# The experts of a hybrid decoder layer: the down product wholly in rounded passes, operations on ScalarE and VectorE merged and put in another order

## The chip, the cores and the metric

The kernel runs on one NeuronCore of a Trainium2 chip. The metric is the device time of one execution in microseconds, the median of several runs. PE is TensorE's matmul, PEld its weight load, DVE is VectorE, ACT is ScalarE, POOL is GpSimd and SP is SyncE, which here only issues DMAs.

## The reference

One layer on 1024 tokens of 1024 features, in float32: adaptive norm, an input projection into three mixers (differential attention, RWKV-7, chunked gMLP), an output projection, and then a mixture of 64 experts, of which each token takes 8. The change touches only the experts:

```python
def expert_block(args):
    tok, e = args
    xb = xt[tok]
    hb = jax.nn.silu(xb @ w1[e]) * (xb @ w3[e])
    return hb @ w2[e]
...
routed = jnp.zeros_like(xt).at[row_tok].add((yb.reshape(P, D) * row_w[:, None]).astype(xt.dtype))
shared = (jax.nn.silu(xt @ ws1) * (xt @ ws3)) @ ws2
return (routed + shared).reshape(Bn, S, D)
```

xt holds the 1024 normalised tokens, w1[e] and w3[e] are 1024 x 256, w2[e] is 256 x 1024. The tolerance of the output needs nearly float32 products.

## The kernel before

The experts run as a software pipeline over blocks of 128 rows. The 64 experts have one to three blocks each, 95 in all; the loop runs over 24 turns of four blocks. A table `tab` in SBUF, made by the router, holds for each block its expert and its weight slot; engines read an entry into a register (`entry`, line 2327, a TENSOR_LOAD in the lists below) and index with it.

A product in nearly float32 is made of three passes in the rounded type f32r. Each operand is split into a rounded high part (a copy on ScalarE into f32r) and a low part (VectorE: operand minus high, again f32r); the product is high x high + low x high + high x low, accumulated in PSUM. A matmul in plain float32 needs no split and is slower on PE. Before, the up product (w1 and w3, 24 matmuls of 512 columns, line 2546) was wholly rounded; of the down product the first half of the contraction (128 of 256) ran in plain float32 (line 2568, two matmuls that the trace records as four), the second half in six rounded ones (line 2572).

For block b, in order, each engine does:

- **PE** (`tensor`): two transposes of the activation of b (line 2559), up of b+1, eight transposes of the rows of b+2 (line 2538), down of b.
- **ACT** (`scalar`): cast of the second half of the transposed activation (actT_high, 2415), two casts of 512 for the high part of w2's second half (2419), two casts of 1024 for half of w1/w3 of b+2 (`split`, 2411), silu of b+1 (2423), x copy of b+2 (two casts of 512 out of PSUM, 2404 and 2405), the other two casts of 1024 for b+3, and last the copy of down's output to SBUF (y copy, two of 512, 2446 and 2447).
- **DVE** (`vector`): a copy of the first half of the transposed activation for the float32 matmuls (into `upper`, 2503), the copies of the scatter and gather indices (2506, 2463), two low parts of w1/w3 (1024 each, 2470), actT_low (2476), two low parts of w2 (512 each, 2479), two more of w1/w3, the activation product silu(h1) * slot weight * h3 (`activate`, 2491), two of x low (2484, 2485), and the copy of the slot weight (slot_w, 2486).
- **POOL** (`gpsimd`): an indirect gather of the rows of b+4 (2377), an indirect scatter-add of y to DRAM (2393), which waits until the one before has landed.
- **SP** (`sync`): weights of an expert, 3 MB, into one of four slots. w1/w3 may be loaded over when their low parts are made (semaphore w_low), w2 when the down matmuls of the slot's last block are over (dn_mm).

Semaphores tie the engines together block by block: x_mm (x transposes done), x_copied, w_high and w_low (split), x_low, up_mm, silu_done, act_ready, at_mm (act transposes done), d_high and d_low (w2's parts), dn_mm, y_ready, y_free (a y buffer is scattered), xw_ready (slot weight). PE's `up` waits for w_low and x_low of its block at the start. Each engine executes in order, so a wait holds up whatever is behind it on that engine.

## Time and profile before

| | us |
|---|---|
| median of 3 runs | 1925.63 (1923.64 to 1930.85) |
| span of the profiled execution | 1924.1 |
| PE busy in the span | 1746.1 |
| DVE busy | 1410.6 |
| ACT busy | 1137.8 |
| POOL busy | 465.8 |

The profiled execution's span lies 1.5 us under the median. The page's busy shares average over stages that differ; the experts' stage, from about 930 to 1896 us, is read by stretches and by the timeline of single blocks. In a timeline a row gives start, length, the instruction, and in brackets how long its engine was idle before it and what ended that. Rows overlap, as an engine takes the next instruction a little before one ends.

### The profile page before, as it was taken

Reading aid. Unit: us, or ns where it says so; the run is one execution under the profiler, and the core shown is the slowest. Engines: PE = TensorE matmul, PEld = TensorE weight load, DVE = VectorE, ACT = ScalarE, POOL = GpSimd, SP = SyncE. Lnnn points to the kernel's source line nnn. Section 1 sums busy time; section 2 is a strip of 40 time slices with the busy share of each in tenths; the row PEclk is TensorE's granted clock in tenths of the full one; section 3 lists DMA queues with packets and bytes.
Section 4 is the critical chain, followed back from the end, with each engine's and each line's share of the span. In section 5 each row is a group of like instructions: output and inputs, shape, how many; then the busy total and the mean of one; then the engine's idle time right before and its main releaser. Section 6 shows DMA issues by size and latency. Waiting matters only on the chain. (4 is left out here: it accounts for less than half of the span.)

```text
span 1924.1 us, 38146 instructions
## 1 busy us (share of the span) xinstructions
PE 1746.1 (91%) x10357; PEld 1353.5 (70%) x10358; DVE 1410.6 (73%) x2642; ACT 1137.8 (59%) x2188; POOL 465.8 (24%) x361
## 2 busy tenths in 40 slices
PE   3998999777599978998699999999999999999994
PEld 2787887555378756776577777777777677777773
DVE  6587651588478756666488888888888788888887
ACT  4411221477466543343477777777777677777776
POOL 0011100000022201336233333332333223333231
PEclk8999999999699978999799999999999999999997
DMA  9267610300200162428789978899888999899975
GB/s 358 82 197 208 199 53 28 130 16 17 93 6 8 33 232 77 111 79 173 243 266 294 298 220 277 252 311 332 266 260 292 315 302 284 259 285 300 316 233 194
DMA packets 132525, 380.04 MB, mean 198 GB/s; under 512 B 27365, under 2 KB 39998, under 8 KB 130380
## 3 DMA queue, kind: packets, MB, share of 16 engines
q1 hardware_dynamic: 97276, 288.36, 43.0%
q0 software_dynamic: 35168, 90.60, 19.5%
q8 instruction: 50, 0.82, 0.2%
q14 instruction: 31, 0.25, 0.0%
HBM read 333.82 MB, written 82.13 MB: 216 GB/s over the span
## 5 line engine op out<-in xcount | busy, mean ns | idle before, releaser
L2470 DVE TENSOR_TENSOR w_low<-w_experts,w_high 128x1024 fp32r<-128x1024 f32 x388 | 457.1, 1219 | 91.6 <-issue 63.4
L2411 ACT CAST w_high<-w_experts 128x1024 fp32r x390 | 390.0, 1049 | 94.8 <-issue 80.4
L2393 POOL DMA_INDIRECT acc<-y_rows,scatter_idx x96 | 185.0, 1927 | 604.8 <-DMA acc<-y_rows,scatter_idx 363.6
L2546 PE MATMUL rbank<-w_high,xT_high 128*128 128x512 f32 x776 | 314.7, 406 | 8.5 <-DVE xT_low L2485 8.5
L2546 PE MATMUL rbank<-w_high,xT_low 128*128 128x512 f32 x776 | 308.4, 397 | 0.0
L2546 PE MATMUL rbank<-w_low,xT_high 128*128 128x512 f32 x776 | 305.6, 394 | 0.0
L2568 PE MATMUL rbank<-w_experts,upper 128*128 x384 | 180.8, 593 | 1.9 <-DVE actT_low L2476 1.9
L2546 PEld LDWEIGHTS rbank<-w_high,xT_high 128*128 128x128 f32 x776 | 147.6, 190 | 40.2 <-DVE xT_low L2485 8.1
L2546 PEld LDWEIGHTS rbank<-w_high,xT_low 128*128 128x128 f32 x776 | 146.8, 189 | 33.4
L2546 PEld LDWEIGHTS rbank<-w_low,xT_high 128*128 128x128 f32 x776 | 147.4, 190 | 31.0
L2377 POOL DMA_INDIRECT gathered<-h,idx x96 | 137.5, 1432 | 44.5 <-issue 27.1
L2419 ACT CAST w_high<-w_experts 128x512 fp32r x192 | 110.3, 626 | 25.2 <-issue 22.5
L2479 DVE TENSOR_TENSOR w_low<-w_experts,w_high 128x512 fp32r<-128x512 f32 x192 | 123.2, 682 | 0.2
L2572 PE MATMUL rbank<-w_high,actT_high 128*128 128x512 f32 x192 | 113.9, 593 | 0.0
L2538 PEld LDWEIGHTS rbank<-ident,gathered 128*128 128x128 f32 x784 | 103.3, 192 | 11.1 <-DMA gathered<-h,idx 2.9
L1722 POOL DMA_INDIRECT lists<-ids,list_dest x64 | 70.0, 1094 | 165.3 <-DVE list_dest L1982 148.2
L525 PE MATMUL pbank<-w_in_high,hT_high 128*128 128x512 f32 x256 | 104.7, 409 | 2.2 <-DVE w_in_low L354 1.9
L2538 PE MATMUL rbank<-ident,gathered 128*128 128x128 f32 x784 | 104.0, 276 | 2.6 <-DMA gathered<-h,idx 2.6
L525 PE MATMUL pbank<-w_in_low,hT_high 128*128 128x512 f32 x256 | 102.3, 399 | 0.0
L525 PE MATMUL pbank<-w_in_high,hT_low 128*128 128x512 f32 x256 | 102.0, 398 | 0.0
L2568 PEld LDWEIGHTS rbank<-w_experts,upper 128*128 128x128 f32 x384 | 65.7, 191 | 48.0 <-issue 48.0
L932 POOL TENSOR_TENSOR r_k<-p_mixed,k 128x256 f32<-128x256 f32 x8 | 6.0, 747 | 341.3 <-DVE operands L1190 341.3
(445 smaller groups left out, 3611.7 us busy)
## 6 DMA issues: line engine op xcount, KB each, us to landing
w_experts<-in_exp_w SPq DMA_DIRECT2D x384, 512.0 KB
qT<-in_w_ada POOLq DMA_DIRECT2D x16, 1024.0 KB, 6.0
w_raw<-in_w_in SPq DMA_DIRECT2D x24, 512.0 KB, 6.8
w_ada<-in_w_ada SPq DMA_DIRECT2D x16, 512.0 KB, 15.1
p_mixed<-mixed SPq DMA_DIRECT2D x8, 512.0 KB, 8.4
w_out<-in_w_out SPq DMA_DIRECT2D x1, 4096.0 KB, 12.5
x_kept<-x SPq DMA_DIRECT2D x8, 512.0 KB
acc_tile<-acc SPq DMA_DIRECT2D x8, 512.0 KB, 7.1
```

The costliest lines, as they stand in the source:

```text
L525: q = mm(bank[u % RING][:], lhs, rhs, start=(k == 0 and i == 0), stop=(k == KC - 1 and i == 2))
L1722: pool.indirect_dma_start(flat, bass.IndirectOffsetOnAxis(ap=w.dest[:, n:n + 1], axis=0), ids[:, t:t + 1], None).then_inc(lists_out[t % 2] ...
L2377: pool.indirect_dma_start(xg[j][:], None, dr["h2"], bass.IndirectOffsetOnAxis(ap=idx[j][:], axis=0), bounds_check=S - 1, oob_is_err=False) ...
L2393: pool.indirect_dma_start(dr["acc"], bass.IndirectOffsetOnAxis(ap=sidx[j][:], axis=0), y[j % 2][:], None, bounds_check=S - 1, oob_is_err=F ...
L2411: act.copy(w13_s[par][0][:, which, k], w13[:, bass.ds(w, 1), which, k].squeeze(1)).then_inc(w_high, 1)
L2419: act.copy(w2_s[half][0], w2[:, bass.ds(w, 1), 1, half * BANK:(half + 1) * BANK].squeeze(1)).then_inc(d_high, 1)
L2470: dve.tensor_tensor(w13_s[par][1][:, which, k], w13[:, bass.ds(w, 1), which, k].squeeze(1), w13_s[par][0][:, which, k], ALU.subtract).then ...
L2479: dve.tensor_tensor(w2_s[half][1], w2[:, bass.ds(w, 1), 1, half * BANK:(half + 1) * BANK].squeeze(1), w2_s[half][0], ALU.subtract).then_in ...
L2538: q = pe.transpose(ps_x[k // 4][:, (k % 4) * P:(k % 4 + 1) * P], xg[j][:, 0:D].rearrange("p (c k) -> p k c", k=KC)[:, k, :], ident[:])
L2546: q = pe.matmul(ps_h[:].rearrange("p (a n) -> p a n", a=2), xT[a][:, k, :], w13_s[par][z][:, :, k, :], start=(k == 0 and m == 0), stop=(k ...
L2568: pe.matmul(ps_y[n][:], aT[:], w2[:, bass.ds(w, 1), 0, n * BANK:(n + 1) * BANK].squeeze(1), start=True, stop=False)
L2572: q = pe.matmul(ps_y[n][:], aT_s[a][:], w2_s[n][z], start=False, stop=(m == 2))
```

## The change

**Down.** The whole contraction is now in rounded form: `down` runs three passes of four matmuls (line 2564 of after): high x high, activation low x weight high, activation high x weight low, with waits on y_ready and d_high ahead, on aT_ready ahead of the second pass and on d_low ahead of the third. The `upper` copy and PE's reads of the table go away.

**Up.** The same 24 matmuls stand as three passes of eight (high x high, weight low, x low) in place of three interleaved ones, with the waits ahead of the pass that needs them: x_copied and w_high, then w_low, then x_low.

**ScalarE.** Merged operations: x copy is one of 1024 over two banks, a half of `split` one cast of 2048, actT_high one of 256, w2's high part one of 2048 (all of w2), the y copy one of 1024. The y copy of b−1 stands at the head of block b, before its down operands; one more follows the loop. The slot weight's copy moves here from VectorE, behind x copy, with a read of the block's expert in front of it.

**VectorE.** Merged operations: half of w1/w3's low part 2048, w2's 2048, actT_low 256, x low 1024; one copy makes both indices (`idx` has two columns, scatter and gather). The order is: low part of the first half of w1/w3, act low, indices, w2's low part, second half of w1/w3, activate, x low.

**SyncE** waits for d_low in place of dn_mm before it loads over a w2 slot. **Addresses** move, the eight PSUM banks become one tensor, `tab` one flat row, and the DMA scratch for dynamic descriptors is set to 8192.

```diff
@@ def scalar(act)
-        def x_copy(n):
+        def x_copy(n, j):
             act.wait_ge(x_mm, n + 1)
-            act.copy(xT[0][:, 0:4, :], ps_x[0][:].rearrange("p (k n) -> p k n", k=4))
-            act.copy(xT[0][:, 4:8, :], ps_x[1][:].rearrange("p (k n) -> p k n", k=4)).then_inc(x_copied, 1)
+            act.copy(xT[0][:], k8(ps_x)).then_inc(x_copied, 1)
+            act.copy(wslot[j][:], xg[j][:, bass.ds(expert_of(act, n) + D, 1)]).then_inc(xw_ready, 1)
...
-            for which, k in pieces:
-                act.copy(w13_s[par][0][:, which, k], w13[:, bass.ds(w, 1), which, k].squeeze(1)).then_inc(w_high, 1)
+            for a in which:
+                act.copy(w13_s[par][0][:, a], w13[:, bass.ds(w, 1), a].squeeze(1)).then_inc(w_high, 2)
...
             act.wait_ge(at_mm, n + 1)
-            act.copy(aT_s[0][:], ps_a[1][:, 0:P]).then_inc(aT_high, 1)
+            act.copy(aT_s[0][:], ps_a).then_inc(aT_high, 1)
...
             act.wait_ge(w2_ready, e + 1)
-            for half in range(2):
-                act.copy(w2_s[half][0], w2[:, bass.ds(w, 1), 1, half * BANK:(half + 1) * BANK].squeeze(1)).then_inc(d_high, 1)
+            act.wait_ge(dn_mm, n + 1)
+            act.copy(w2_s[0][:], w2[:, bass.ds(w, 1)].squeeze(1)).then_inc(d_high, 1)
...
+        def y_copy(n, j):
+            act.wait_ge(y_free, n + 3)
+            act.wait_ge(dn_mm, n + 2)
+            act.copy(y[j % 2][:].rearrange("p (b n) -> p b n", b=2), ps_y).then_inc(y_ready, 1)
...
+                    y_copy(b - 1, (j + 3) % 4)
                     down_operands(b)
-                    split(b + 2, j % 2, PIECES[2:])
+                    split(b + 2, j % 2, range(1, 2))
                     act.wait_ge(act_ready, b + 1)
                     silu(b + 1)
-                    x_copy(b + 2)
-                    split(b + 3, (j + 1) % 2, PIECES[:2])
-                    act.wait_ge(y_free, b + 3)
-                    act.wait_ge(dn_mm, b + 2)
-                    act.copy(y[j % 2][:, 0:BANK], ps_y[0][:])
-                    act.copy(y[j % 2][:, BANK:], ps_y[1][:]).then_inc(y_ready, 1)
+                    x_copy(b + 2, (j + 2) % 4)
+                    split(b + 3, (j + 1) % 2, range(1))
+        y_copy((nb + 3) // 4 * 4 - 1, 3)
@@ def vector(dve)
-                    dve.wait_ge(at_mm, b + 1)
-                    dve.wait_ge(dn_mm, b + 1)
-                    dve.tensor_copy(aT[:], ps_a[0][:, 0:P])
-                    dve.wait_ge(y_free, b + 1)
-                    dve.wait_ge(idx_ready, b + 1)
-                    step.then(dve.tensor_copy(sidx[j][:], idx[j][:]))
-                    index(b + 4, j)
-                    split_rest(b + 2, j % 2, (0, 1))
+                    split_rest(b + 2, j % 2, range(1))
+                    act_rest(b)
+                    indices(i, j)
                     down_rest(b)
-                    split_rest(b + 2, j % 2, (2, 3))
+                    split_rest(b + 2, j % 2, range(1, 2))
                     activate(b + 1, (j + 1) % 4)
-                    x_rest(b + 2, (j + 2) % 4)
-                step.restart()
+                    x_rest(b + 2)
@@ def tensor(pe)
         def up(n, par):
+            pe.wait_ge(x_copied, n + 1)
+            pe.wait_ge(w_high, n * 4 + 4)
+            up_pass(n, par, 0, 0)
             pe.wait_ge(w_low, n * 4 + 4)
+            up_pass(n, par, 0, 1)
             pe.wait_ge(x_low, n + 1)
-            for k in range(KC):
-                for m, (a, z) in enumerate(PASSES):
...
+            up_pass(n, par, 1, 0).then_inc(up_mm, 1)
...
+        def down(n):
+            pe.wait_ge(y_ready, n + 1)
+            pe.wait_ge(d_high, n + 1)
+            down_pass(0, 0)
+            pe.wait_ge(aT_ready, n + 1)
+            down_pass(1, 0)
+            pe.wait_ge(d_low, n + 1)
+            down_pass(0, 1).then_inc(dn_mm, 1)
...
-                    e, w = entry(pe, 0, b, E - 1), entry(pe, 1, b, SLOTS - 1)
-                    pe.wait_ge(w2_ready, e + 1)
-                    pe.wait_ge(aT_ready, b + 1)
-                    pe.wait_ge(y_ready, b + 1)
-                    for n in range(2):
-                        pe.matmul(ps_y[n][:], aT[:], w2[:, bass.ds(w, 1), 0, n * BANK:(n + 1) * BANK].squeeze(1), start=True, stop=False)
...
+                    down(b)
@@ def sync(sp)
-                sp.wait_ge(dn_mm, sp.value_load(tab[0:1, 2, bass.ds(after, 1)], min_val=1, max_val=BLOCKS) + 1)
+                sp.wait_ge(d_low, sp.value_load(tab[0:1, bass.ds(after + ENDS, 1)], min_val=1, max_val=BLOCKS))
```

On PE, from the x transposes (from ident and gathered) to the next act transposes (ident and act), this stands in a block before; w_experts is the raw weight slot, ISA and REGISTER_ALU are waits and register work:

```order
L2538 MATMUL rbank<-ident,gathered_4438 128x128 x8
L2327 REGISTER_ALU
L2327 TENSOR_LOAD tab
...
L2568 MATMUL rbank<-w_experts,upper 128x512
L2568 ISA
L2568 MATMUL rbank<-w_experts,upper 128x512
L2570 ISA
L2572 MATMUL rbank<-w_high_7985,actT_high 128x512
L2572 MATMUL rbank<-w_low,actT_high 128x512
L2572 MATMUL rbank<-w_high_7985,actT_low 128x512
...
L2559 MATMUL rbank<-ident,act 128x128 x2
```

and this in after:

```order
L2564 MATMUL rbank<-w_high,actT_high 128x512 x4
L2564 MATMUL rbank<-w_high,actT_low 128x512 x4
L2564 MATMUL rbank<-w_low,actT_high 128x512 x4
L2578 MATMUL rbank<-ident,act 128x128 x2
```

The two float32 matmuls on the raw weight and the table reads are gone; low parts of w2 come last.

On ACT, from the silu (ACTIVATE) and x copy (xT_high) to the y copy, this stands in a block before; w_high is here the high part of w1/w3, in two buffers that alternate:

```order
L2423 ACTIVATE act<-rbank 128x256
L2403 REGISTER_ALU
L2404 CAST xT_high<-rbank 128x512
L2405 CAST xT_high<-rbank 128x512
L2327 ISA
L2327 TENSOR_LOAD tab
L2327 ISA x3
L2327 TENSOR_LOAD tab
...
L2411 COPY w_high_7992<-w_experts 128x1024
L2411 ISA
L2411 COPY w_high_7992<-w_experts 128x1024
L2446 COPY y_rows_7994<-rbank 128x512
```

and this in after, from x copy on:

```order
L2406 CAST xT_high<-rbank 128x1024
L2327 TENSOR_LOAD tab
L2327 ISA x2
L2407 ISA
L2407 COPY slot_w_7998<-gathered_4438 128x1
L2327 ISA
L2327 TENSOR_LOAD tab
L2327 ISA x2
L2330 ISA
L2330 TENSOR_LOAD tab
...
L2413 COPY w_high_7991<-w_experts 128x2048
L2430 COPY y_rows_7993<-rbank 128x1024
```

A third read of the table and the slot weight's copy stand between x copy and the cast; the y copy keeps its place behind that cast.

## Rows read from the trace of the kernel before

**Rows 1.** The page, parts 1 and 2: engines' busy time; granted clock in 40 slices.

```profile
span 1924.1 us, 38146 instructions
PE 1746.1 (91%) x10357; PEld 1353.5 (70%) x10358; DVE 1410.6 (73%) x2642; ACT 1137.8 (59%) x2188; POOL 465.8 (24%) x361
PEclk8999999999699978999799999999999999999997
```

**Rows 2.** One line's instructions, L2411: first and last start, its waits (us, times).

```profile
L2411 ACT CAST w_high<-w_experts x390: 1035/1049/1092, 930.1 to 1896.2; 128x1024 fp32r x195
...
  SPq L2345: 14.4, 5
```

**Rows 3.** Busy time by stretch; behind POOL the granted clock, DMA share, GB/s.

```profile
1100.00:1200.00 100.00, 99.64 (x447) 76.33 (x446) 83.60 (x144) 77.53 (x122) 38.46 (x22) 1.00 0.82 254
1500.00:1600.00 100.00, 95.38 (x424) 72.28 (x424) 81.11 (x136) 75.59 (x121) 27.59 (x19) 1.00 0.93 313
1700.00:1800.00 100.00, 99.65 (x449) 76.71 (x448) 82.92 (x141) 78.55 (x124) 33.37 (x20) 1.00 0.96 308
```

**Rows 4.** The timeline of PE, forms apart: down of a block and the act transposes.

```profile
1415.52 1.88 PE L2568 MATMUL rbank<-w_experts,upper 128*128 x4
...
1417.47 0.40 PE L2572 MATMUL rbank<-w_low,actT_high 128*128 128x512 f32 x1
...
1418.40 0.40 PE L2572 MATMUL rbank<-w_high,actT_low 128*128 128x512 f32 x1
1418.64 0.39 PE L2559 MATMUL rbank<-ident,act 128*128 128x128 f32 x2
```

**Rows 5.** The page, part 5: groups; busy us, mean ns of one, idle before.

```profile
L2470 DVE TENSOR_TENSOR w_low<-w_experts,w_high 128x1024 fp32r<-128x1024 f32 x388 | 457.1, 1219 | 91.6 <-issue 63.4
L2411 ACT CAST w_high<-w_experts 128x1024 fp32r x390 | 390.0, 1049 | 94.8 <-issue 80.4
...
L2419 ACT CAST w_high<-w_experts 128x512 fp32r x192 | 110.3, 626 | 25.2 <-issue 22.5
L2479 DVE TENSOR_TENSOR w_low<-w_experts,w_high 128x512 fp32r<-128x512 f32 x192 | 123.2, 682 | 0.2
```

**Rows 6.** The timeline of DVE in the same block.

```profile
1413.13 1.28 DVE L2479 TENSOR_TENSOR w_low<-w_experts,w_high 128x512 fp32r<-128x512 f32 x2
...
1416.61 0.47 DVE L2491 SCALAR_TENSOR_TENSOR act<-act,slot_w,rbank 128x256 f32<-128x256 f32 x1
```

**Rows 7.** The timeline of ACT over two blocks, with their x copies and w13 casts.

```profile
1405.90 0.58 ACT L2404 CAST xT_high<-rbank 128x512 fp32r<-128x512 f32 x1 [0.45 <-PE rbank L2538]
...
1408.13 2.00 ACT L2411 CAST w_high<-w_experts 128x1024 fp32r x2 [1.15 <-issue]
1410.03 0.57 ACT L2446 COPY y_rows<-rbank 128x512 f32<-128x512 f32 x1
...
1411.14 1.16 ACT L2419 CAST w_high<-w_experts 128x512 fp32r x2
1412.18 2.01 ACT L2411 CAST w_high<-w_experts 128x1024 fp32r x2
...
1415.72 0.59 ACT L2404 CAST xT_high<-rbank 128x512 fp32r<-128x512 f32 x1 [0.45 <-PE rbank L2538]
...
1417.20 2.00 ACT L2411 CAST w_high<-w_experts 128x1024 fp32r x2 [0.41 <-issue]
```

**Rows 8.** The timeline of POOL over the same two blocks: the gathers.

```profile
1406.10 1.40 POOL L2377 DMA_INDIRECT gathered<-h,idx  x1 [0.30 <-issue]
...
1414.79 1.66 POOL L2377 DMA_INDIRECT gathered<-h,idx  x1 [0.30 <-issue]
```

**Rows 9.** The timelines of POOL and ACT in a loaded stretch.

```profile
1601.27 1.60 POOL L2393 DMA_INDIRECT acc<-y_rows,scatter_idx  x1 [6.59 <-DMA acc<-y_rows,scatter_idx]
...
1612.74 2.03 POOL L2393 DMA_INDIRECT acc<-y_rows,scatter_idx  x1 [8.25 <-DMA acc<-y_rows,scatter_idx]
...
1611.94 0.59 ACT L2446 COPY y_rows<-rbank 128x512 f32<-128x512 f32 x1 [1.23 <-POOLq L2392]
```

More of the change, by code:

```diff
@@ L1591, in norm_route_experts @@
         cleared = keep["spent"]
-        bank = [ctx.enter_context(nc.psum_tensor(f"rbank{n}", [P, BANK], F32)) for n in range(8)]
+        banks = ctx.enter_context(nc.psum_tensor("rbank", [P, 8, BANK], F32))
+        bank = [banks[:, n, :] for n in range(8)]
         ident, upper, w_out, seen, tab, lists = (keep[n] for n in ("ident", "upper", "w_out", "seen", "tab", "list_ids"))
@@ L2282, in experts @@
     xg01, xg23 = XG_AT[0], XG_AT[2]
-    w2_low = at("w2_low", [P, 2, BANK], xg01 + 2 * row, F32R)
-    w2_high = [at(f"w2_high{n}", [P, BANK], xg01 + 2 * row + (2 + n) * BANK * 4, F32R) for n in range(2)]
+    w2_s = [keep["w2_high"], at("w2_low", [P, FC, D], xg01 + 2 * row, F32R)]
     sg = at("act", [P, F], xg01 + 2 * row + 4 * BANK * 4)
@@ L2293, in experts @@
     assert half1 + 5 * D * 4 <= xg23
-    aT_s = [at("actT_high", [P, P], W_OUT_AT + 8 * D * 4, F32R), at("actT_low", [P, P], small, F32R)]
-    wslot = [at(f"slot_w{j}", [P, 1], small + P * 4 + j * 32) for j in range(4)]
-    sidx = [at(f"scatter_idx{j}", [P, 1], small + P * 4 + (4 + j) * 32, I32) for j in range(4)]
-    assert small + P * 4 + 8 * 32 <= W_OUT_AT and W_OUT_AT + 8 * D * 4 + P * 4 <= 224 * 1024
-    aT = keep["upper"]
-    w2_s = [[w2_high[n][:], w2_low[:, n]] for n in range(2)]
-    PASSES = ((0, 0), (0, 1), (1, 0))
-    PIECES = [(which, slice(half * KC // 2, (half + 1) * KC // 2)) for which in range(2) for half in range(2)]
-    bank = keep["rbank"]
-    ps_x, ps_y, ps_h, ps_a = bank[0:2], bank[2:4], bank[4], bank[5:5 + FC]
+    aT_s = [at("actT_high", [P, FC, P], w13_at + 8 * D * 4, F32R), keep["actT_low"]]
+    wslot = [at(f"slot_w{j}", [P, 1], small + j * 32) for j in range(4)]
+    assert small + 4 * 32 <= w13_at and w13_at + 8 * D * 4 + FC * P * 4 < 224 * 1024
+    banks = keep["rbank"]
+    k8 = lambda x: x.rearrange("p b (k n) -> p (b k) n", k=KC // 2)
+    ps_x, ps_y, ps_h = banks[:, 0:2, :], banks[:, 2:4, :], banks[:, 4, :]
+    ps_a = banks[:, 5, 0:FC * P].rearrange("p (k n) -> p k n", k=FC)
+    list_turns = lists[:, 0:NB // 4 * 4].rearrange("p (n c) -> p c n", c=4)
     held = sem("held")
     w13_in, w2_in = keep["w13_in"], keep["w2_in"]
-    w13_ready, w2_ready, dve_step = sem("w13_ready"), sem("w2_ready"), sem("e_dve_step")
+    w13_ready, w2_ready = sem("w13_ready"), sem("w2_ready")
     w_high, w_low, x_low = sem("w_high"), sem("w_low"), sem("x_low")
-    aT_high, d_high, d_low = sem("aT_high"), sem("w2_high"), sem("w2_low")
+    aT_high, d_high, d_low = sem("aT_high"), sem("d_high"), sem("d_low")
     xg_in, idx_ready = keep["xg_in"], keep["idx_ready"]
@@ L2457, in vector @@
     def vector(dve):
-        step = Steps(dve, dve_step)
         dve.wait_ge(tab_done, 1)
         nb = n_blocks(dve)
-        def index(n, j):
-            dve.tensor_copy(idx[j][:], lists[:, bass.ds(n, 1)]).then_inc(idx_ready, 1)
-        def split_rest(n, par, pieces):
-            w = entry(dve, 1, n, SLOTS - 1)
-            for m in pieces:
-                which, k = PIECES[m]
-                dve.wait_ge(w_high, n * 4 + m + 1)
-                dve.tensor_tensor(w13_s[par][1][:, which, k], w13[:, bass.ds(w, 1), which, k].squeeze(1),
-                                  w13_s[par][0][:, which, k], ALU.subtract).then_inc(w_low, 1)
@@ L2473, in down_rest @@
-        def down_rest(n):
-            w = entry(dve, 1, n, SLOTS - 1)
-            dve.wait_ge(aT_high, n + 1)
-            dve.tensor_tensor(aT_s[1][:], ps_a[1][:, 0:P], aT_s[0][:], ALU.subtract).then_inc(aT_ready, 1)
-            for half in range(2):
-                dve.wait_ge(d_high, n * 2 + half + 1)
-                dve.tensor_tensor(w2_s[half][1], w2[:, bass.ds(w, 1), 1, half * BANK:(half + 1) * BANK].squeeze(1), w2_s[half][0],
-                                  ALU.subtract).then_inc(d_low, 1)
@@ L2482, in x_rest, with indices, split_rest @@
-        def x_rest(n, j):
+        def indices(i, j):
+            dve.wait_ge(y_free, i * 4 + j + 1)
+            dve.tensor_copy(idx[j][:], list_turns[:, j, bass.ds(i, 2)]).then_inc(idx_ready, 1)
+        def split_rest(n, par, which):
+            w = slot_of(dve, n)
+            for a in which:
+                dve.wait_ge(w_high, n * 4 + 2 * a + 2)
+                dve.tensor_tensor(w13_s[par][1][:, a], w13[:, bass.ds(w, 1), a].squeeze(1), w13_s[par][0][:, a],
+                                  ALU.subtract).then_inc(w_low, 2)
@@ L2639, in build @@
         sb = lambda n, s: ctx.enter_context(nc.sbuf_tensor(n, s, F32))
-        keep = {"spent": [], "ident": sb("ident", [P, P]), "upper": sb("upper", [P, P]), "eps": sb("eps", [P, 4])}
+        w2_high = ctx.enter_context(nc.sbuf_tensor("w2_high", [P, FC, D], F32R))
+        keep = {"spent": [], "w2_high": w2_high, "ident": sb("ident", [P, P])}
+        keep["upper_at"] = nc.sbuf_base
+        keep["upper"] = sb("upper", [P, P])
+        keep["eps"] = sb("eps", [P, 4])
         with ExitStack() as qkv:
```

108 lines of the change are left out of this document (62 added, 46 removed).

## The prediction

> **What bounds the kernel now.** I read the page's busy times and slices first: PE is busy 91% of the span, and the clock row stands at 9 from the 21st slice of 48.1 us to the last but one [rows 1]. The change touches the experts, which fill the time from 930.1 to 1896.2 [rows 2]. The table of stretches says what limits there: between 1100 and 1200 PE is busy 99.64 of 100 us at a granted clock of 1.00 (2.4 GHz, the upper of its two levels), DVE 83.60, ACT 77.53, DMA 0.82 [rows 3]. So PE sets the pace, and removed matmul time counts in full until something else is late. By 1700 the DMA share is 0.96 with PE still at 99.65 [rows 3]: transport is the nearest to it there.
>
> What is late next is read from the timelines of one block. A block lasts 9.8 us on PE. The act transposes of a block stand at 1418.64 [rows 4], and DVE's activate, which they need, ran from 1416.61 to 1417.08 [rows 6]: done 1.56 us before it was asked for. That 1.56 us is the whole slack of the path through ScalarE and VectorE, and the question of this change is whether it lasts.
>
> **The change, part by part.**
>
> *Down in rounded form.* The first half now runs from 1415.52 to 1417.24 (the f32r steps from 1417.47 to 1418.40 are four of .233, and one step back from 1417.47 is 1417.24) = 1.72 us. The other half is six matmuls, 1417.24 to 1418.64 = 1.40 [rows 4]. Twelve f32r matmuls take 2.80 in place of 3.12. Saved: .33 us in 96 blocks (two w2 casts of each, x192 [rows 5]) = **−31.7 us**, as long as PE sets the pace. Up keeps its 24 matmuls in another order, at the same spacing: nothing. Its x_low wait comes 16 matmuls later, a slack that PE has no use for. PE's two table reads before down go away; they lay under the x transposes: nothing. Down now waits on one more operand at its start (w2_high whole) and d_low only before its last four; behind these waits PE holds the act transposes and the next up.
>
> *ScalarE.* Casting the whole of w2 is one cast of 2048 where two of 512 took 1.04 (1411.14 to 1412.18) [rows 7]. A cast of 512 has 626 ns, one of 1024 1049 [rows 5], so 423 per 512 more, and 2048 takes 1049 + 2 x 423 = 1.90. The pair of 1024 takes 1.90 from start to the next start (1408.13 to 1410.03) [rows 7]; merged, 1.90 less the .1 by which the next one starts early = 1.80. x copy and y copy gain .05 each. Added is the slot_w copy with a table read in front of it, between x copy and the w13 cast. Busy time rises by some .7 us a block, of 9.45 at PE's new pace: 77.5% becomes 88%, no bound by itself, but the order of its steps is one.
>
> *VectorE.* It loses the upper copy, one index copy and slot_w (.29 + .15 + .15, short), and gains w2's other half: 1219 for 1024 and 682 for 512 [rows 5] make 1219 + 2 x 537 = 2.29 for 2048, handed on .08 early = 2.21. Two of 512 take 1.28 now, so w2 costs .95 more, and the two w13 rests .07 less each. About 8.5 of 9.45 us: 90%, not yet the bound.
>
> *The path through both.* From x copy's start to the act transposes two blocks on PE gives: 1405.90 [rows 7] is block b+2's, its own act transposes are those after 1418.64, at 1418.64 [rows 4], 12.74 us; two downs less .66 = **12.08** allowed. What the path takes in the new order: x copy start to the w13 cast is 1.48 with two table reads (1415.72 to 1417.20) [rows 7], .74 a read, so with a third 2.2; first w13 cast 1.80; y copy and act cast 1.2 (1.11 now, 1410.03 to 1411.14 [rows 7], .1 for the doubled act); w2 cast 1.90; hand-over .1; VectorE's w2 rest 2.21; second w13 rest 2.21; activate .47 [rows 6]; hand-over .06. Sum **12.15**. Before, the half w2 was cast by 1412.30 [rows 7] and taken up at 1413.13 [rows 6], behind the first w13 rests and off this path; now it is cast at 7.1 of the 12.15, when VectorE (first rest from 4.1, 2.21, act rest and indices) is through at about 7.0. So the slack of 1.56 is gone, and the path is .07, say .1, too long: .1 in each of 48 pairs = **+4 us**. Bounds: the third read is hidden under x copy (0 in place of .7: no cost) or has all of the .74 and a copy of .15 not overlapped (12.3, +11).
>
> The Trainium skill speaks here against my .1 a pair ("VectorE: DVE Perf Modes", section "The TRN2 errata — SBUF-src ops pay a fixed extra latency per instruction"): a ScalarE operation from SBUF pays 224 cycles once per instruction, "a single large tile pays it once", which is 187 ns at its 1.2 GHz for each pair merged, where the rows give .10. By the page the path would be some .26 shorter by estimate, and the +4 would be zero.
>
> *Slow table reads.* In 25 of the 96 blocks the w13 cast starts some .85 later after x copy than in the others: 1405.90 to 1408.13 is 2.23, 1415.72 to 1417.20 is 1.48 [rows 7]. In the first GpSimd was building the gather at 1406.10 to 1407.50, across the reads; in the second it ended at 1416.45, before them [rows 8]. Today these .85 fit in the slack of 1.56 and cost nothing. With no slack left each one costs; three reads in a row catch the gather more often, about a third of 96 blocks, 32; where two neighbours are hit the second costs nothing, since PE is late already: 20 x .8 = **+16 us**. Bounds: nothing (if the reads run ahead), and 48 x .85 = 41 (every pair hit).
>
> *Transport.* SP frees a w2 slot at VectorE's w2 rest, no longer after down: some 3 us earlier per expert, which helps. ScalarE waited for weights 5 times for 14.4 us in all [rows 2]; this stays within 3 us of itself. The scatter-adds follow each other at 1601.27 and 1612.74, 11.5 us apart, each waiting for the one before, and ScalarE's y copy at 1611.94 waited 1.23 for that [rows 9]. That is slower than the 9.8 of a block, and a faster PE meets it sooner: in a run of nine or so such blocks .33 x 9 = 3 is given back, and a little at the weights: **+4 us**; bounds 0 and 20 (all of the gain in the stretches at 0.93 to 0.96).
>
> *The rest.* Moved addresses, the flat table, one PSUM tensor for all banks and the smaller descriptor scratch move no instruction in these stages: nothing. The scratch is unshown in the trace; if it made GpSimd wait for space, that wait would stand in front of gather or scatter, and GpSimd is idle two thirds of the time (33.37 of 100 us [rows 3]).
>
> Sum: −31.7 + 4 + 16 + 4 = −7.7. Against the span of 1924.1 [rows 1] this is 1916.4; the median of the runs, 1925.63, lies 1.5 above it: **1918**.
>
> **Rivals.**
> A, PE stays the pace: the path ends before PE asks, since the reads run under x copy or the merged operations are shorter than the rows say; then slow reads fall into slack again. For it: steady 1.56 us today. Against: the sum above. −31.7 + 10 for transport and a few slow reads = 1924.1 − 21.7 + 1.5 = 1904. The page's fixed cost points this way without reaching it.
> S, slower: the table reads are slow in nearly every pair. The gather follows the scatter, and the scatter waits for the landing of the one before; if that locks onto the phase of x copy, ScalarE's three reads meet it each time. Price .85 in 48 pairs = 41, + 4 + 4 − 31.7 = +17: 1943; it decides from some 40 of the 48 pairs on. For it: two of the three engines in it have a fixed order. Against: 25 of 96 today, at the same triggers.
> N, the gain is not there: transport sets the pace where DMA is at 0.93 or more, and gives back 20 of 31.7, with the path's 4 and half of the slow reads: −31.7 + 20 + 4 + 8 = 0: 1925, from 1921 to 1930. For it: scatters 11.5 apart. Against: PE at 99.65 in the fullest stretch.
>
> **How the numbers follow.** Forecast .51 (1909 to 1927: path between 0 and +11, reads between 8 and 24), A .24 (1898 to 1909), N .12, S .13. A measurement of this kernel can tell about 0.5% from no change, 9.6 us: faster is under 1916.0, slower over 1935.3. Of the forecast's .51 some .21 lies under 1916, with A's .24 this is .45 faster; .13 slower; .42 the same. The range leaves out the lower part of A and most of S: 1900 to 1935.
>
> **What would show it.** Down as three rows of 2.8 us in all instead of 3.12: the first step. If PE's share of a quiet stretch falls below 98% with waits of the act transposes on activate, the path has become the pace, as I say; if it stays at 99.6, A. Table reads: gaps from x copy to the w13 cast of 2.2 and, in a third of blocks, 3; if they are 1.5 the third read was hidden. Waits of y copy on the scatter, in sum over 10 us, would be N. The prediction is wrong if the path is off by .3 either way: 48 x .3 is 14 us, more than the gain I leave.

## The result and the profile after

Before 1924.92 us and after 1929.95, medians of 18 runs each (1916.27 to 1930.85, and 1924.49 to 1940.05). The ratio is 1.0033 with an interval of 1.002 to 1.0047: the change makes the kernel slower by about a third of a per cent. The time lies in the stated range of 1900 to 1935, but outside the 1909 to 1927 of the main case, and on the other side of before than the forecast of 1918.

The page of after, parts 1 and 5, with the groups that answer to [rows 1] and [rows 5]:

```profile
span 1929.1 us, 35025 instructions
PE 1724.3 (89%) x10549; PEld 1377.9 (71%) x10549; DVE 1459.4 (76%) x1964; ACT 1188.9 (62%) x1802; POOL 522.9 (27%) x361
...
L2474 DVE TENSOR_TENSOR w_low<-w_experts,w_high 128x2048 fp32r<-128x2048 f32 x194 | 443.6, 2287 | 50.7 <-ACT w_high L2413 43.5
L2413 ACT CAST w_high<-w_experts 128x2048 fp32r x195 | 372.0, 1908 | 86.4 <-issue 82.1
L2396 POOL DMA_INDIRECT acc<-y_rows,idx x96 | 205.0, 2136 | 561.8 <-DMA acc<-y_rows,idx 434.1
...
L2380 POOL DMA_INDIRECT gathered<-h,idx x96 | 172.8, 1800 | 46.1 <-issue 26.2
```

PE has 21.8 us less to do than in [rows 1], and the span is longer. VectorE's and ScalarE's merged operations last what was forecast (2287 against 2290, 1908 against 1900). What nobody touched moved too: GpSimd's scatter-adds went from 1927 ns to 2136 and its gathers from 1432 to 1800. On the page of before these two groups read:

```profile
L2393 POOL DMA_INDIRECT acc<-y_rows,scatter_idx x96 | 185.0, 1927 | 604.8 <-DMA acc<-y_rows,scatter_idx 363.6
...
L2377 POOL DMA_INDIRECT gathered<-h,idx x96 | 137.5, 1432 | 44.5 <-issue 27.1
```

The length of such an instruction on GpSimd is called building below: it is the time in which GpSimd prepares the DMA, whose data then land later.

Busy time by stretch, the columns of [rows 3]:

```profile
1100.00:1200.00 100.00, 99.31 (x479) 81.46 (x478) 90.58 (x74) 84.31 (x83) 37.26 (x21) 1.00 0.84 261
...
1300.00:1400.00 100.00, 94.27 (x447) 75.73 (x445) 85.46 (x70) 80.42 (x77) 40.73 (x20) 1.00 0.89 280
...
1500.00:1600.00 100.00, 92.83 (x438) 73.47 (x436) 82.75 (x65) 78.42 (x78) 35.57 (x19) 1.00 0.92 300
...
1700.00:1800.00 100.00, 96.54 (x460) 78.37 (x460) 87.11 (x71) 81.55 (x81) 34.70 (x18) 1.00 0.95 310
```

The granted clock is 1.00, the upper level of 2.4 GHz, in all four, as before. In the quiet stretch from 1100 PE still sets the pace. In the later ones PE, VectorE and ScalarE all have gaps at once: something else sets it.

The table of waits of after, from 970 to 1895 (us, times, longest); POOLq is GpSimd's sequencer, which tells that a y buffer is free:

```profile
POOL acc L2396 <- DMA acc<-y_rows,idx: 434.1, 71, 9.7
...
ACT y_rows L2430 <- POOLq L2395: 47.0, 30, 3.8
```

and of line 2578, PE's act transposes, over the whole execution, what ended their idle time (us, times; matmul and weight load are counted apart, so one wait can stand in it twice):

```profile
  DVE act L2493: 92.0, 106
```

ScalarE's y copy waited 30 times, 47.0 us, for a free y buffer; before it was once, for the 1.23 of [rows 9]:

```profile
ACT y_rows L2446 <- POOLq L2392: 1.2, 1, 1.2
```

One such chain in after, in the timelines of POOL, ACT, DVE and PE in turn:

```profile
1282.11 1.59 POOL L2396 DMA_INDIRECT acc<-y_rows,idx  x1 [5.28 <-DMA acc<-y_rows,idx]
...
1294.14 1.60 POOL L2396 DMA_INDIRECT acc<-y_rows,idx  x1 [9.11 <-DMA acc<-y_rows,idx]
...
1293.42 1.02 ACT L2430 COPY y_rows<-rbank 128x1024 f32<-128x1024 f32 x1 [3.84 <-POOLq L2395]
...
1296.98 2.29 DVE L2484 TENSOR_TENSOR w_low<-w_experts,w_high 128x2048 fp32r<-128x2048 f32 x1 [1.74 <-ACT w_high L2421]
...
1301.92 0.50 PE L2578 MATMUL rbank<-ident,act 128*128 128x128 f32 x2 [1.39 <-DVE act L2493]
```

Read downwards: the scatter-add of 1282.11 lands some 11 us later, since the next one, which waits for it, starts at 1294.14. It holds a y buffer until then, so ScalarE stands still for 3.84 us ahead of the y copy. Behind that copy on ScalarE's queue stand the act cast and the w2 cast; VectorE waits for the w2 cast 1.74, and PE for VectorE 1.39.

In the quiet stretch the same path looks like this (PE; ACT; DVE; PE):

```profile
1146.47 1.17 PE L2564 MATMUL rbank<-w_high,actT_high 128*128 128x512 f32 x4
1147.48 1.10 PE L2564 MATMUL rbank<-w_high,actT_low 128*128 128x512 f32 x4
1148.42 1.10 PE L2564 MATMUL rbank<-w_low,actT_high 128*128 128x512 f32 x4
1149.36 0.40 PE L2578 MATMUL rbank<-ident,act 128*128 128x128 f32 x2
...
1146.76 1.01 ACT L2406 CAST xT_high<-rbank 128x1024 fp32r<-128x1024 f32 x1 [0.45 <-PE rbank L2534]
1147.66 0.19 ACT L2407 COPY slot_w<-gathered 128x1 f32 x1
1148.80 1.91 ACT L2413 CAST w_high<-w_experts 128x2048 fp32r x1 [0.94 <-issue]
...
1158.26 0.48 DVE L2493 SCALAR_TENSOR_TENSOR act<-act,slot_w,rbank 128x256 f32<-128x256 f32 x1
...
1158.80 0.50 PE L2578 MATMUL rbank<-ident,act 128*128 128x128 f32 x2
```

Down lasts 2.89 here (1146.47 to 1149.36), against 3.12 in [rows 4]. From x copy's start (1146.76) to the act transposes two blocks on (1158.80) it is 12.04, and activate ends .06 ahead of them (1158.74): the slack of 1.56 of [rows 6] is used up to the last.

**Where the time went.** Mean distances between the act transposes of neighbouring blocks, from all their rows in the timeline of PE, third block on (93 distances): 9.90 before and 10.055 after, +14.4 us. The entry into the stage takes some of it back: between the transpose of the list rows (923.72 before, 918.01 after) and the third block's act transposes (965.4, 954.5) there are 5.2 us less. Another 5.7 come from the time ahead of the list rows. They can't be put down to the change, since executions scatter by more: e1_drop below, the same kernel as after up to there, reaches its list rows at 927.43. The end is 1.5 longer. 14.4 − 5.2 − 5.7 + 1.5 = 5.0, the difference of the two spans.

The 5.2 of the entry are for the most part one wait and the clock behind it. PE before, first, and after:

```profile
941.41 0.50 PE L2559 MATMUL rbank<-ident,act 128*128 128x128 f32 x2 [1.43 <-DVE act L2491]
943.18 0.79 PE L2546 MATMUL rbank<-w_high,xT_high 128*128 128x512 f32 x1 [1.27 <-DVE xT_low L2485]
...
934.86 2.11 PE L2548 MATMUL rbank<-w_high,xT_high 128*128 128x512 f32 x8
```

and busy time over the second up of each (the granted clock stands behind POOL):

```profile
943.20:949.20 6.00, 6.00 (x14) 4.74 (x15) 5.05 (x9) 3.69 (x6) 2.04 (x1) 0.50 0.98 369
...
934.90:940.40 5.50, 5.50 (x24) 4.56 (x25) 4.25 (x5) 5.50 (x5) 0.00 (x0) 1.00 1.00 386
```

Before, PE waited 1.43 us for activate and then 1.27 for x low, and the granted clock fell to .50, the lower level of 1.2 GHz: 14 matmuls in 6.00 us where after has 24 in 5.50. The second up took 8.40 us (943.18 to 951.58) against 5.59 (934.86 to 940.45), 2.8 of the 5.2, and started 1.3 later behind the act transposes. The profiles of e3_scratch, e5_merged and e9_before_split, whose up is that of before, show the same fall there; after and the kernels made from it show none.

With 9.45 as the floor of a block after, the 93 blocks lie some 56 us over it: 43.8 in the 33 blocks in which the y copy waited, 7.0 in 13 others with a late table read, 5.6 in the 47 that remain, of which 1.7 are one block (from 1601) with the clock at .50. Before lay over its floor too, 12.0 us over 9.77. 56 less 12.0, and less 93 x .32 for the lower floor, gives the +14.4.

### The profile page after: what moved, and what is told of

It reads as the page before. It is cut to its first block and busy times, and to the rows that moved or that the text cites. A ratio compares the mean times of both kernels' runs of the same rounds, so it can differ in the third digit from the quotient of the medians.

```text
span 1929.1 us, 35025 instructions
## 1 busy us (share of the span) xinstructions
PE 1724.3 (89%) x10549; PEld 1377.9 (71%) x10549; DVE 1459.4 (76%) x1964; ACT 1188.9 (62%) x1802; POOL 522.9 (27%) x361
## 5 line engine op out<-in xcount | busy, mean ns | idle before, releaser
L2474 DVE TENSOR_TENSOR w_low<-w_experts,w_high 128x2048 fp32r<-128x2048 f32 x194 | 443.6, 2287 | 50.7 <-ACT w_high L2413 43.5
L2413 ACT CAST w_high<-w_experts 128x2048 fp32r x195 | 372.0, 1908 | 86.4 <-issue 82.1
L2396 POOL DMA_INDIRECT acc<-y_rows,idx x96 | 205.0, 2136 | 561.8 <-DMA acc<-y_rows,idx 434.1
L2484 DVE TENSOR_TENSOR w_low<-w_experts,w_high 128x2048 fp32r<-128x2048 f32 x96 | 220.1, 2293 | 65.1 <-ACT w_high L2421 63.3
L2548 PE MATMUL rbank<-w_high,xT_high 128*128 128x512 f32 x776 | 207.2, 409 | 1.1 <-issue 1.1
L2548 PE MATMUL rbank<-w_low,xT_high 128*128 128x512 f32 x776 | 195.6, 394 | 0.0
L2548 PE MATMUL rbank<-w_high,xT_low 128*128 128x512 f32 x776 | 194.6, 393 | 0.0
L2421 ACT CAST w_high<-w_experts 128x2048 fp32r x96 | 183.9, 1915 | 8.5 <-issue 8.0
L2488 DVE TENSOR_TENSOR xT_low<-rbank,xT_high 128x1024 fp32r<-128x1024 f32 x98 | 119.1, 1216 | 5.8 <-ACT xT_high L2406 5.8
L2406 ACT CAST xT_high<-rbank 128x1024 fp32r<-128x1024 f32 x98 | 99.5, 1015 | 33.7 <-PE rbank L2534 33.5
L2564 PE MATMUL rbank<-w_low,actT_high 128*128 128x512 f32 x384 | 105.6, 397 | 1.5 <-DVE w_low L2484 1.5
L2564 PE MATMUL rbank<-w_high,actT_low 128*128 128x512 f32 x384 | 104.9, 395 | 0.0
```

The lines of the kernel that those rows point to most:

```text
L2396: pool.indirect_dma_start(dr["acc"], bass.IndirectOffsetOnAxis(ap=idx[j][:, 0:1], axis=0), y[j % 2][:], None, bounds_check=S - 1, oob_is_e ...
L2406: act.copy(xT[0][:], k8(ps_x)).then_inc(x_copied, 1)
L2413: act.copy(w13_s[par][0][:, a], w13[:, bass.ds(w, 1), a].squeeze(1)).then_inc(w_high, 2)
L2421: act.copy(w2_s[0][:], w2[:, bass.ds(w, 1)].squeeze(1)).then_inc(d_high, 1)
L2474: dve.tensor_tensor(w13_s[par][1][:, a], w13[:, bass.ds(w, 1), a].squeeze(1), w13_s[par][0][:, a], ALU.subtract).then_inc(w_low, 2)
L2484: dve.tensor_tensor(w2_s[1][:], w2[:, bass.ds(w, 1)].squeeze(1), w2_s[0][:], ALU.subtract).then_inc(d_low, 1)
```

## The experiments

Two theories were set against each other first. "Scatter": the chain of scatter-adds, each waiting for the landing of the one before, has become the pace. "Path": the longer path through ScalarE and VectorE has, and the y copy's waits only lie inside it. Under the first theory there were two causes to tell apart: "held" (GpSimd's building of descriptors is held up by VectorE's longer operations) and "load" (shorter blocks and earlier weight loads press on the DMA engines).

**e1_drop: the changed kernel, its scatter-adds dropped.**

```diff
-                                            bounds_check=S - 1, oob_is_err=False, compute_op=ALU.add).then_inc(y_out, 16)
+                                            bounds_check=0, oob_is_err=False, compute_op=ALU.add).then_inc(y_out, 16)
```

> The changed kernel with the scatter-add's bound lowered so that all rows but that of token 0 are left out: GpSimd still builds the descriptors and waits for them in turn, but almost nothing is written (the routed part of the output is missing). Theory 'scatter' (the chain of scatter-adds sets the pace of the changed kernel, through the y copy's waits of 47.0 us for a free y buffer): these waits fall to under 5 us and the time by about the 43.8 us that the blocks with such a wait are over 9.45: 1883 to 1895. Rival 'path' (PE's 92 us of waits for activate come from the longer path through ScalarE and VectorE and the y copy's waits only lie inside them): 1915 or more, with the waits for activate still at 70 or more.

Measured: 1890.48, ratio 0.9806 (0.9746 to 0.9865). PE's waits for activate and a stretch:

```profile
PEld rbank L2578 <- DVE act L2493: 15.5, 47, 0.4
```

```profile
1300.00:1400.00 100.00, 100.00 (x481) 82.31 (x480) 91.41 (x74) 85.96 (x84) 43.95 (x22) 1.00 0.67 232
```

No y copy waits are left, PE is busy all the time between 1300 and 1400, and blocks take 9.54 on average. "Scatter" stands, "path" falls: what remains of it are 15.5 us in waits of .4 at most. Nor does a single block have a late table read here.

**e2_halves: the changed kernel, VectorE's low parts in halves again.**

```diff
-                dve.tensor_tensor(w13_s[par][1][:, a], w13[:, bass.ds(w, 1), a].squeeze(1), w13_s[par][0][:, a],
-                                  ALU.subtract).then_inc(w_low, 2)
+                for h in range(2):
+                    k = slice(h * KC // 2, (h + 1) * KC // 2)
+                    dve.tensor_tensor(w13_s[par][1][:, a, k], w13[:, bass.ds(w, 1), a, k].squeeze(1), w13_s[par][0][:, a, k],
+                                      ALU.subtract).then_inc(w_low, 1)
...
-            dve.tensor_tensor(w2_s[1][:], w2[:, bass.ds(w, 1)].squeeze(1), w2_s[0][:], ALU.subtract).then_inc(d_low, 1)
+            dve.tensor_tensor(w2_s[1][:, 0], w2[:, bass.ds(w, 1), 0].squeeze(1), w2_s[0][:, 0], ALU.subtract)
+            dve.tensor_tensor(w2_s[1][:, 1], w2[:, bass.ds(w, 1), 1].squeeze(1), w2_s[0][:, 1], ALU.subtract).then_inc(d_low, 1)
```

> The changed kernel with VectorE's three low parts of 2048 each cut in two of 1024 again, nothing else. Theory 'held' (GpSimd cannot build descriptors while VectorE is inside one of these subtractions, so that longer ones lengthen the gather from 1432 to 1800 ns and the scatter from 1927 to 2136, and with them the scatter chain): gather back at 1.40 to 1.50 us, scatter at 1.90 to 2.00, the y copy's waits down from 47 to 20 to 35; VectorE pays some .24 us a block, of which .16 a pair of blocks lies on the path (8 us): 1918 to 1928. Rival 'load' (the chain is slow because faster blocks and earlier weight loads press on the DMA engines; building has no part): waits of 40 to 50 and a time of 1930 to 1940.

**e5_merged: the reverse, the kernel before with that merging alone** (line 2470 as one subtraction of 2048).

```diff
...
-                dve.wait_ge(w_high, n * 4 + m + 1)
-                dve.tensor_tensor(w13_s[par][1][:, which, k], w13[:, bass.ds(w, 1), which, k].squeeze(1),
-                                  w13_s[par][0][:, which, k], ALU.subtract).then_inc(w_low, 1)
+                dve.wait_ge(w_high, n * 4 + m + 2)
+                dve.tensor_tensor(w13_s[par][1][:, which], w13[:, bass.ds(w, 1), which].squeeze(1),
+                                  w13_s[par][0][:, which], ALU.subtract).then_inc(w_low, 2)
```

> The kernel before with VectorE's low parts of w1/w3 merged from two of 1024 into one of 2048 each, nothing else. Theory 'held': gather from 1.43 to 1.65 or more, scatter from 1.93 to 2.0 or more; block pace as before since PE has 1.56 us of slack, y waits from 1.2 to 5 to 15: 1922 to 1932. Rival 'load': gather 1.43 and scatter 1.93 stay, 1920 to 1928.

Measured: e2_halves 1924.35, ratio to before 0.9986 (0.9958 to 1.0014), so some .5% better than the change as it is; e5_merged 1941.67, ratio 1.0062 (1.0033 to 1.0091), slower than before by that one edit. The y copy's waits and GpSimd's groups of the page, of e2_halves:

```profile
ACT y_rows L2430 <- POOLq L2395: 12.8, 7, 3.4
```

```profile
L2396 POOL DMA_INDIRECT acc<-y_rows,idx x96 | 182.3, 1899 | 613.9 <-DMA acc<-y_rows,idx 388.9
...
L2380 POOL DMA_INDIRECT gathered<-h,idx x96 | 124.9, 1302 | 47.6 <-issue 26.1
```

and of e5_merged:

```profile
ACT y_rows L2446 <- POOLq L2392: 20.7, 10, 4.6
```

```profile
L2393 POOL DMA_INDIRECT acc<-y_rows,scatter_idx x96 | 198.6, 2068 | 571.5 <-DMA acc<-y_rows,scatter_idx 356.8
...
L2377 POOL DMA_INDIRECT gathered<-h,idx x96 | 174.5, 1818 | 46.0 <-issue 26.2
```

Building follows the width of VectorE's subtractions in both directions, in both kernels: gathers 1432 and 1302 with 1024, 1800 and 1818 with 2048; scatters 1927 and 1899, 2136 and 2068. The y copy's waits follow: 47.0 down to 12.8, 1.2 up to 20.7. How far they follow is less sure, since the profile of e2_halves is of its fastest execution (1915.41) and that of e5_merged of its slowest (1948.21). In e2_halves gathers and waits came out under what was expected (1.40 to 1.50, and 20 to 35); e5_merged cost more than was expected of it (1922 to 1932). "Held" stands. In e5_merged VectorE's subtraction also starts later, since it needs both casts; but PE's waits for activate only go from 3.7 to 8.0 us there. The 12.8 that e2_halves keeps, against 1.2 before, goes with the rest of the change, the shorter blocks first of all; no run separates these.

**e3_scratch: the kernel before with the scratch for dynamic descriptors at 8192.**

```diff
+        sb("pad", [P, 2048])
...
-    nc = bacc.Bacc("TRN2", target_bir_lowering=False, num_devices=1)
+    nc = bacc.Bacc("TRN2", target_bir_lowering=False, num_devices=1, dynamic_dma_scratch_size=8192)
```

> The kernel before with the scratch for dynamic descriptors at 8192 as in the changed one (a pad of the same size keeps all addresses). Theories 'held' and 'load': nothing moves: gather 1.43 us, scatter 1.93, 1920 to 1930. Rival 'scratch' (half the room makes GpSimd wait before it builds): gather at 1.7 to 1.9 and scatter at 2.1 or more as in the changed kernel, and y copy waits over 10 us.

Measured: 1928.89, ratio 1.0005 (0.998 to 1.0029); gathers 1354 ns, scatters 1941. The scratch has no part in it.

**e7_dnmm: the changed kernel, w2 slots freed by the down matmuls again.**

```diff
-                sp.wait_ge(d_low, sp.value_load(tab[0:1, bass.ds(after + ENDS, 1)], min_val=1, max_val=BLOCKS))
+                sp.wait_ge(dn_mm, sp.value_load(tab[0:1, bass.ds(after + ENDS, 1)], min_val=1, max_val=BLOCKS) + 1)
...
```

> The changed kernel with SyncE waiting for the down matmuls again (dn_mm) before it loads over a w2 slot, some 3 us later than in the change. Theory 'held': the scatter's waits don't hang on it: y copy waits 35 to 60, 1925 to 1936. Rival 'load' (the earlier weight loads collide with the scatters): waits under 25 and 1914 to 1924.

Measured: 1928.13, ratio 1.0016 (0.9989 to 1.0043); the y copy waited 22 times, 42.4 us; scatters 2157 ns. The earlier weight loads are not the cause, and not worth anything measurable either.

**e4_slot: the changed kernel, slot weight and its table read back on VectorE.**

```diff
             act.copy(xT[0][:], k8(ps_x)).then_inc(x_copied, 1)
-            act.copy(wslot[j][:], xg[j][:, bass.ds(expert_of(act, n) + D, 1)]).then_inc(xw_ready, 1)
...
             dve.tensor_tensor(xT[1][:], k8(ps_x), xT[0][:], ALU.subtract).then_inc(x_low, 1)
+            dve.tensor_copy(wslot[j][:], xg[j][:, bass.ds(expert_of(dve, n) + D, 1)]).then_inc(xw_ready, 1)
...
```

> The changed kernel with the slot weight's copy and its table read back on VectorE, behind x low, as before the change; nothing else. The path through ScalarE gets shorter by the third read (x copy to w13 cast 1.5 in place of 2.04). Theory 'scatter chain sets the pace': quiet blocks go from 9.54 to 9.45 and the 13 blocks with a slow read lose their 7 us, but the y copy's waits of 47.0 take most of that back, since the chain of scatters has its own pace: waits 50 to 65, 1922 to 1930. Rival 'path': the whole 12.6 us of path and slow reads are won: 1914 to 1919, waits of 47 or less.

Measured: 1927.24, ratio 1.0008 (0.9977 to 1.0038), and

```profile
ACT y_rows L2429 <- POOLq L2395: 51.6, 31, 4.2
```

PE's waits for activate, its rows and those of PEld in the table of waits together (one wait can stand in both), fall from 86.2 to 53.9 us, the y copy's waits rise from 47.0 to 51.6, and little is won: a shorter path is given back to the chain of scatters.

**e6_split and e8_split_slot: the scatter-add as two chains.** The output accumulates in two DRAM tensors of 512 columns each, with a semaphore each; a half waits only for its own half of the block before. What fills and reads the accumulators outside the loop goes by halves as well. Both have the halves of e2_halves, e8_split_slot also the slot weight on VectorE.

```diff
...
                     pool.wait_ge(y_out, b * 16)
+                    pool.sem_inc(held, 1)
+                    pool.indirect_dma_start(dr["acc0"], bass.IndirectOffsetOnAxis(ap=idx[j][:, 0:1], axis=0), y[j % 2][:, 0:BANK], None,
+                                            bounds_check=S - 1, oob_is_err=False, compute_op=ALU.add).then_inc(y_out, 16)
+                    pool.wait_ge(y_out1, b * 16)
                     pool.sem_inc(y_free, 1)
-                    pool.indirect_dma_start(dr["acc"], bass.IndirectOffsetOnAxis(ap=idx[j][:, 0:1], axis=0), y[j % 2][:], None,
-                                            bounds_check=S - 1, oob_is_err=False, compute_op=ALU.add).then_inc(y_out, 16)
+                    pool.indirect_dma_start(dr["acc1"], bass.IndirectOffsetOnAxis(ap=idx[j][:, 0:1], axis=0), y[j % 2][:, BANK:], None,
+                                            bounds_check=S - 1, oob_is_err=False, compute_op=ALU.add).then_inc(y_out1, 16)
...
```

> The changed kernel with VectorE's halves of e2_halves, and the scatter-add split by columns into two accumulators in DRAM (512 columns each), each with its own semaphore, so that the first half of a block need not wait for the second half of the one before. Theory 'chain' (waiting for each landing in turn sets the pace): the y copy's waits fall under 3 us and the time to 1890 to 1905, in spite of twice as many descriptors. Rival 'building' (a scatter costs by its descriptors, so that two halves cost 1.9 us of GpSimd each and the chain gets longer): waits over 30, 1925 to 1945.

> e6_split with the slot weight's copy back on VectorE as in e4_slot. Theory 'chain': with no wait for the scatter in the way, the path counts in full: PE at 9.45 a block, no blocks over it for a slow read: 5 to 10 us under e6_split, 1883 to 1897. Rival: VectorE, with halves and slot copy at 92% or more, is the bound: the same as e6_split or slower.

Measured: e6_split 1902.68, ratio 0.9875 (0.9833 to 0.9916); e8_split_slot 1888.26, ratio 0.9799 (0.9759 to 0.9838). Of e6_split GpSimd's two halves, then of e8_split_slot a stretch:

```profile
L2401 POOL DMA_INDIRECT acc<-y_rows,idx x96 | 190.0, 1979 | 340.1 <-ACT y_rows L2440 187.4
...
L2405 POOL DMA_INDIRECT acc<-y_rows,idx x96 | 173.8, 1810 | 71.2 <-DMA acc<-y_rows,idx 28.5
```

```profile
1300.00:1400.00 100.00, 100.00 (x485) 83.18 (x484) 94.70 (x117) 86.32 (x75) 55.18 (x32) 1.00 0.95 299
```

A half takes GpSimd as long as a whole scatter, as the rival "building" said, yet the y copy waits for none of them any more: GpSimd has the time (55 of 100 us busy in e8_split_slot), and the round trip was the price. By the semaphore events the halves land 7.45 and 7.99 us after their start on average in e6_split and the next one can start .83 later: 8.3 and 8.8, under the 9.45 of a block. From e2_halves to e6_split, which differ in the two chains alone, it is 22 us. With the chain out of the way the slot weight's way back to VectorE is worth the full amount that e4_slot couldn't show: 14 us between e6_split and e8_split_slot, more than the 5 to 10 expected. e8_split_slot is the fastest kernel of this study, 2% under before and as fast as e1_drop, which leaves the scattering out. VectorE at 94.70 is now close behind PE.

**e9_before_split and e10_merged_split: what the parts are worth with the chain out of the way.** The first is the kernel before with two chains, the second e8_split_slot with VectorE's low parts merged as in the change.

> The kernel before with the scatter-add split into two accumulators, as in e6_split; nothing of the change. Before had 1.2 us of y copy waits and some 12.5 us of stalls over its block pace of 9.775. Theory 'scatter chain': before was just short of it in its profiled run, and its chain costs it only in some executions (1916 to 1939): 1912 to 1920. Rival 'chain cost before too': under 1908, so that e8_split_slot owes most of its gain to the split alone and not to the rounded down.

> e8_split_slot with VectorE's low parts merged to 2048 again (the change's form), so that the scatter chain is out of the way and only the merging differs. Theory 'held': building takes longer again (gather 1.8 to 2.1, scatter halves over 2.05 each), but with two chains there is room: VectorE saves .24 us a block, PE's waits for activate fall: 1884 to 1892, the same as e8_split_slot within 4. Rival: with three builds a block, each held up to 2.2 us, GpSimd becomes late: y copy waits over 10 and 1895 or more.

Measured: e9_before_split 1919.25, ratio 0.9961 (0.9939 to 0.9982). So the split alone gives .4%, and from there to e8_split_slot it is 1919.25 − 1888.26 = 31 us: most of the gain forecast for the rounded down is there once nothing stands in its way. In the profiles some 25 us of it lie in the blocks (9.87 to 9.60) and some 4 in the shorter entry; e8_split_slot also has the other parts of the change, and no run has the rounded down alone. e10_merged_split 1894.25, ratio 0.9832 (0.9786 to 0.9878), slower than expected, but its interval overlaps that of e8_split_slot: what merging costs with two chains is not shown. Building of the scatters takes longer again (1954 and 1908 in e8_split_slot), that of the gathers hardly (1485 against 1388, where 1.8 to 2.1 was expected), and the y copy waits again, in spite of two chains:

```profile
ACT y_rows L2439 <- POOLq L2404: 7.2, 8, 1.9
```

```profile
L2401 POOL DMA_INDIRECT acc<-y_rows,idx x96 | 222.5, 2318 | 212.6 <-DMA acc<-y_rows,idx 143.2
L2405 POOL DMA_INDIRECT acc<-y_rows,idx x96 | 206.0, 2146 | 112.2 <-DMA acc<-y_rows,idx 74.4
```

## Why the prediction was wrong, step by step

**Down: −31.7, nearly right.** It lasts 2.89 in place of 3.12 in a quiet block of after, and the floors of blocks are 9.41 and 9.52 in turn in e8_split_slot against 9.71 and 9.83 before, .30 a block or some 29 us in 96. The sum booked .33, where its own 3.12 − 2.80 is .32.

**The path: +4, right in kind and low in size.** Foreseen were 12.15 against 12.08 allowed, .1 a pair; the rows give 12.04 and no slack. The third read and the slot copy cost .56 (2.04 from x copy to the cast against 1.48 in [rows 7]), not .7. The 47 quiet blocks lie 3.9 us over the floor, without the one with the low clock. In e1_drop, where the path is all that is left, blocks take 9.46 and 9.62 in turn against the 9.41 and 9.52 of e8_split_slot, .15 a pair: 7 us had it shown in all blocks, inside the bounds of 0 and 11. The Trainium skill ("VectorE: DVE Perf Modes", section "The TRN2 errata — SBUF-src ops pay a fixed extra latency per instruction") would have given, by estimate from its 224 cycles, 187 ns for each ScalarE pair merged. Two casts of 1024 took 1.90 from start to the next start in [rows 7]; one of 2048 lasts 1908 ns in its group above and hands on some .1 early, 1.81. That is .09 saved: the rows decide, and the path did not get its .26.

**Late table reads: +16, too much.** Outside the blocks with a y copy wait there were 13, worth 7.0.

**Transport: +4, the step that failed.** The blocks with a y copy wait carry 43.8 us, over twice the upper bound of 20; even without the 12.0 that before lay over its own floor it is 32. The mechanism had its row ([rows 9], scatters 11.5 apart) and its rival, N, whose 1921 to 1930 holds the measured time; N was given .12. That N's number is met is partly luck, since its 20 for transport was as short, and the entry's 5.2 and the 5.7 from ahead of it lie on the other side. Two things went wrong in sizing the term. First, it was priced as a few runs of nine blocks that lose .33 each; but the chain has a pace of its own. By the semaphore events of the trace the last part of a scatter-add lands 8.64 us after its start on average before and 8.99 after, and the next one that waits for it starts .87 later: 9.50 and 9.86. Before, that was under the 9.77 of PE's blocks; after, it is .41 over 9.45, by estimate 38 of the 43.8 us in 93 blocks. Single landings took from 4.6 to 11.4 us before, and two y buffers can only smooth that. An average against an average would have shown 9.50 against 9.45, without any slower building: the chain takes over before the .33 is won. What that costs by itself can't be read from the averages; the 22 us between e2_halves and e6_split are the nearest to it. Second, GpSimd was dismissed as idle two thirds of the time (in the paragraph on the scratch). Its building lies on the chain whatever its busy share, and the change made it .21 longer (1927 to 2136), the larger part of the .35 that the chain's pace grew by.

**VectorE's merging: "the two w13 rests .07 less each", wrong in sign.** It was booked as a small gain. e5_merged shows it to cost .6% by itself while there is one chain. That it does so by way of GpSimd (below) is read from its rows: longer building, and y copy waits of 20.7 us.

**What was not foreseen at all:** the entry of the stage, 5.2 us shorter, 1.3 since up starts without x low and 2.8 since the clock stays up behind it. It was written off as "a slack that PE has no use for". Without it after would be slower by some .6%.

Of the signs named ahead, "waits of y copy on the scatter, in sum over 10 us, would be N" was the one that decided.

## What to carry to other kernels

Where steps form a chain that waits for each landing in turn, work out the chain's own mean pace (round trip and hand-over) and set it beside the block's, before pricing a faster block: here a stage at 99% PE was .3 us a block from the next bound. An engine's busy share says nothing about that. Two independent chains of half the width removed the bound here, though each half cost as much to issue as the whole. And with indirect DMAs running, wide VectorE operations with both inputs in SBUF have a price on GpSimd. Cutting them was worth some .5% here while there was one chain; with two chains no clear gain is shown.

## What the runs showed of the hardware

GpSimd's building of an indirect DMA that started inside a VectorE subtraction with both inputs in SBUF got through only when that subtraction had ended. The timelines of POOL and DVE in after:

```profile
1085.77 1.54 POOL L2380 DMA_INDIRECT gathered<-h,idx  x1 [0.30 <-issue]
1091.91 1.60 POOL L2396 DMA_INDIRECT acc<-y_rows,idx  x1 [4.60 <-issue]
1093.81 3.00 POOL L2380 DMA_INDIRECT gathered<-h,idx  x1 [0.30 <-issue]
...
1084.11 2.29 DVE L2474 TENSOR_TENSOR w_low<-w_experts,w_high 128x2048 fp32r<-128x2048 f32 x1 [1.08 <-ACT w_high L2413]
...
1091.91 1.22 DVE L2488 TENSOR_TENSOR xT_low<-rbank,xT_high 128x1024 fp32r<-128x1024 f32 x1
1093.61 2.29 DVE L2474 TENSOR_TENSOR w_low<-w_experts,w_high 128x2048 fp32r<-128x2048 f32 x1 [0.48 <-ACT w_high L2413]
```

The gather of 1093.81 began .20 into a subtraction that ended at 1095.90, and took until 1096.81, .91 behind that end; that of 1085.77 ended at 1087.31, .91 behind the subtraction's end at 1086.40. So it is from 960 on: the 60 gathers that start inside one end .90 after it and the 59 scatters 1.47 after it, to .01 from the 10th to the 90th in a hundred, while the other 33 and 34 take 1.03 and 1.59. The exceptions are a gather and a scatter that started within .04 of the subtraction's start and took 1.03 and 1.59. The scatter of 1091.91 ran beside x low, which has one input in PSUM, and took its 1.60. A subtraction that started after the build did not hold it either: 32 such gathers took 1.04 at most, 21 scatters 1.60. So the width of VectorE's operation bounds what a build can lose: at most 1.0 us with 1024 (before: a gather of 2.01, a scatter of 2.61), 2.1 with 2048 (after: 3.13 and 3.62). How many builds start inside one is a matter of phase, so that a mean does not follow the width alone: gathers took 1670 ns in e9_before_split with 1024 and 1485 in e10_merged_split with 2048. The Trainium skill states the rule ("SBUF — State Buffer", section "SBUF: two separate sides"): VectorE with two SBUF inputs contends with a GpSimd operation that reads SBUF, whoever starts first holding it for a whole instruction; the traces agree for these indirect DMAs, whose indices lie in SBUF. The prediction did not weigh it.

Left open: why the table reads of ScalarE are late in some blocks. Before, 40 of 558 reads between 970 and 1890 took over .6 us, and 33 of these ran beside the building of a gather [rows 8]. But that alone is not enough: in e1_drop 141 reads ran beside one, and none of its reads took over .32. What e1_drop lacks is the writing of the scatters; how that would reach the reads no run shows.
